# Half of the key tiles leave PSUM through ScalarE instead of VectorE in a fused decoder kernel

## What was changed

In every pair, the eviction of the keys of tiles 1 and 3 is issued by ScalarE, as an activation with the function Identity and the bias, in the same place of the step at which ScalarE evicts queries. Those of tiles 0 and 2 stay on VectorE. As two engines now finish key tiles, each has a semaphore of its own, and whoever waits for keys or for their bank waits on the one that applies.

```diff
--- before.py
+++ after.py
@@ -81,6 +81,10 @@
     ("fin", 0): ["st"] * 8, ("fin", 1): ["ln", "rst"], **{("fin", i): ["fx"] * FINISH[i] for i in (2, 4, 6, 8, 10, 12)},
 }
 FREED_BY = {"prep": "b3", "k": "kev", "q": "qev", "v": "vev", "z": "zb", "out": "xb", "fin": "ln"}
+
+
+def freed_by(task):
+    return "kea" if task.kind == "k" and task.tt % 2 else FREED_BY[task.kind]
 
 
 class Waits:
@@ -214,7 +218,7 @@
                 if t.bank:
                     p = tasks.index(t)
                     t.bankno = (128 + p) % 6
-                    t.bank_free = ("gemm", 128 + p - 6) if p < 6 else (FREED_BY[tasks[p - 6].kind], tasks[p - 6].at[FREED_BY[tasks[p - 6].kind]])
+                    t.bank_free = ("gemm", 128 + p - 6) if p < 6 else (freed_by(tasks[p - 6]), tasks[p - 6].at[freed_by(tasks[p - 6])])
                 self.step(t, 0, self.front)
                 self.inflight.append([t, 1])
             if 2 <= i < 10:
@@ -239,11 +243,11 @@
 
     def step(self, task, i, where):
         where.append((task, i))
-        for name in COUNTS.get((task.kind, i), ()):
+        for name in (["kea"] if (task.kind, i, task.tt % 2) == ("k", 1, 1) else COUNTS.get((task.kind, i), ())):
             self.cnt[name] = self.cnt.get(name, 0) + 1
             task.at[name] = self.cnt[name]
         if task.bank and i == task.free_at:
-            self.freed = (FREED_BY[task.kind], task.at[FREED_BY[task.kind]])
+            self.freed = (freed_by(task), task.at[freed_by(task)])
             self.bank_busy = False
         if i == task.nsteps - 1:
             task.done = True
@@ -416,13 +420,13 @@
         s_zero, s_b4 = sem("s_zero"), sem("s_b4")
         s_cu, s_t1, s_t2, s_y, s_xa = sem("s_cu"), sem("s_t1"), sem("s_t2"), sem("s_y"), sem("s_xa")
         s_b3, s_fold, s_vev, s_xb, s_fx = sem("s_b3"), sem("s_fold"), sem("s_vev"), sem("s_xb"), sem("s_fx")
-        s_zg, s_kev = sem("s_zg"), sem("s_kev")
+        s_zg, s_kev, s_kea = sem("s_zg"), sem("s_kev"), sem("s_kea")
         s_min, s_F, s_T, s_D, s_A, s_oz = (sem("s_" + k) for k in ("min", "F", "T", "D", "A", "oz"))
 
         s_st, s_prepA, s_g, s_oA = sem("s_st"), sem("s_prepA"), [sem("s_g%d" % g) for g in range(4)], sem("s_oA")
         s_prep, s_pj, s_out = sem("s_prep"), sem("s_pj"), sem("s_out")
         s_qk, s_m1, s_av = sem("s_qk"), sem("s_m1"), sem("s_av")
-        freed_sem = {"b3": s_b3, "kev": s_kev, "qev": s_qev, "vev": s_vev, "zb": s_zb, "xb": s_xb, "ln": s_ln}
+        freed_sem = {"b3": s_b3, "kev": s_kev, "kea": s_kea, "qev": s_qev, "vev": s_vev, "zb": s_zb, "xb": s_xb, "ln": s_ln}
 
         units = make_units()
         n = len(units)
@@ -445,6 +449,13 @@
 
             if no >= 0:
                 w.wait_ge(emptied[no % 4], no // 4 + 1)
+
+        def keys_in(w, jh, tt):
+
+            if tt % 2:
+                w.wait_ge(s_kea, at("k", jh, tt, "kea"))
+            else:
+                w.wait_ge(s_kev, at("k", jh, tt, "kev"))
 
         def normalized(w, tt):
 
@@ -699,7 +710,8 @@
             part(plan.front)
 
             w.wait_ge(s_xa, 32)
-            w.wait_ge(s_kev, 3)
+            w.wait_ge(s_kev, 2)
+            w.wait_ge(s_kea, 1)
             w.wait_ge(s_qev, 3)
             w.wait_ge(s_vev, 3)
             w.wait_ge(s_zb, 3)
@@ -739,7 +751,7 @@
                 u = s + 5
                 if 0 <= u < n:
                     jh, qt, b = units[u]
-                    w.wait_ge(s_kev, at("k", jh, b // 2, "kev"))
+                    keys_in(w, jh, b // 2)
                     w.wait_ge(s_qev, at("q", jh, qt, "qev"))
                     if u > 0:
                         w.wait_ge(s_E, u)
@@ -861,6 +873,13 @@
                             w.wait_ge(s_qk, 20 * (t.jh - 1))
                         e.activation(out=qT[:, buf, tl(t.tt)], in_=bank(t), func=AF.Identity, bias=bias3[:, buf, 2:3],
                                      scale=1.0).then_inc(s_qev, 1)
+                    elif t.kind == "k" and i == 1 and t.tt % 2 == 1:
+                        w.wait_ge(s_pj, t.at["pj"])
+                        w.wait_ge(s_b3, 2 * t.jh + 1)
+                        if t.jh >= 2:
+                            w.wait_ge(s_qk, 20 * (t.jh - 1))
+                        e.activation(out=kT[:, buf, tl(t.tt)], in_=bank(t), func=AF.Identity, bias=bias3[:, buf, 0:1],
+                                     scale=1.0).then_inc(s_kea, 1)
                     elif t.kind == "z" and i == 2:
                         w.wait_ge(s_zb, t.at["zb"])
                         e.activation(out=ez, in_=zb, func=AF.Exp, scale=-1.0).then_inc(s_ez, 1)
@@ -975,7 +994,8 @@
                         w.wait_ge(s_prep, 2 * t.jh + 2)
                         if t.jh >= 2:
 
-                            w.wait_ge(s_kev, at("k", t.jh - 2, 3, "kev"))
+                            keys_in(w, t.jh - 2, 2)
+                            keys_in(w, t.jh - 2, 3)
                             w.wait_ge(s_qev, at("q", t.jh - 2, 3, "qev"))
                             w.wait_ge(s_zb, at("z", t.jh - 2, 3, "zb"))
                             w.wait_ge(s_vev, at("v", t.jh - 2, 3, "vev"))
@@ -997,7 +1017,7 @@
                         w.wait_ge(s_zb, t.at["zb"])
                         w.wait_ge(s_zs, t.at["zs"])
                         e.tensor_tensor(out=gate(t.jh, t.tt), in0=zb, in1=ez, op=ALU.mult).then_inc(s_zg, 1)
-                    elif t.kind == "k" and i == 1:
+                    elif t.kind == "k" and i == 1 and t.tt % 2 == 0:
                         w.wait_ge(s_pj, t.at["pj"])
                         w.wait_ge(s_b3, 2 * t.jh + 1)
                         if t.jh >= 2:
```

## The computation

```python
z = jnp.einsum('bhqd,bhkd->bhqk', qb, kb) * inv_sqrt_d
mask = kpos < qpos
log_beta = jax.nn.log_sigmoid(z)
log_1m_beta = jnp.where(mask, log_beta - z, 0.0)
suffix = lax.cumsum(log_1m_beta, axis=3, reverse=True) - log_1m_beta
a = jnp.where(mask, jnp.exp(log_beta + suffix), 0.0)
o = jnp.einsum('bhqk,bhkd->bhqd', a.astype(vb.dtype), vb)
```

## Where the time went without the edit

| | |
|---|---|
| timed runs | 1073.85 and 1138.5 us, median 1106.18 |
| profiled execution | 1076.34 us; span of its slowest core 1074.8 us, the others 1069.5 to 1073.6 |
| TensorE busy over the span | 943.9 us (88%) |
| VectorE busy over the span | 906.8 us (84%) |
| ScalarE busy over the span | 779.0 us (72%) |
| 600 to 700 us: TensorE / VectorE / ScalarE busy | 89.66 / 97.34 / 95.19 us, granted clock 1.00 |

### Its profile

One profiled execution on the slowest core, in us unless ns is written; L12 is line 12 of the kernel. 1 busy time (PEld: TensorE's weight loads), 2 busy tenths in 40 slices (PEclk: granted clock), 3 DMA queues, 4 the chain that ended last, 5 costly groups with the idle time before them and its releaser, 6 DMA issues.

```text
span 1074.8 us, 19187 instructions; the slowest of 8 cores (1069.5 to 1074.8 us)
## 1 busy us (share of the span) xinstructions
PE 943.9 (88%) x6006; PEld 407.6 (38%) x6112; DVE 906.8 (84%) x1532; ACT 779.0 (72%) x935; POOL 100.1 (9%) x111
## 2 busy tenths in 40 slices
PE   1499999999999979989989989989999999998975
PEld 0145444344444434334334334334334334433322
DVE  1744868889858669999999999999999999889986
ACT  3036434246445259999999999999999999899973
POOL 0121311211354000000000000000000000000000
PEclk9689999999999999999999999999999999999988
DMA  9999853752430012020020020020020022000113
GB/s 240 262 199 223 163 191 118 236 176 79 111 66 1 1 20 41 1 40 1 2 40 1 1 41 2 1 40 2 2 40 2 1 40 20 2 1 1 79 79 157
DMA packets 20466, 73.13 MB, mean 68 GB/s; under 512 B 4240, under 2 KB 4240, under 8 KB 19472
## 3 DMA queue, kind: packets, MB, share of 16 engines
q1 hardware_dynamic: 11088, 48.83, 13.2%
q0 software_dynamic: 9280, 23.07, 12.7%
HBM read 84.47 MB, written 8.39 MB: 86 GB/s over the span
## 4 chain that ended last, share of the span: by engine, by line
PE 53%; issue 14%; ACT 13%; DVE 13%; DMA 5%; DVEq 0%; SPq 0%; ACTq 0%
PE ps L684 16%; PE ps L646 9%; PE ps L591 5%; DMA xn_sb<-modT 5%; ACT scratch_sb L909 5%; PE ps L725 4%; PE ps L734 4%; ACT scratch_sb L894 4%; PE ps L752 3%; PE ps L597 3%; PE ps L713 3%; PE ps L655 2%; PE ps L758 2%; DVE scratch_sb L1145 2%; ACT scratch_sb L899 1%
## 5 line engine op out<-in xcount | busy, mean ns | idle before, releaser
L909 ACT ACTIVATE scratch_sb<-ps 128x2048 bf16<-128x2048 f32 (+1 forms) x160 | 275.1, 1720 | 31.2 <-PE ps L758 23.5
L646 PE MATMUL ps<-xn_sb,wch_sb 128*128 128x512 bf16 x750 | 179.5, 380 | 17.0 <-DVE scratch_sb L1012 7.2
L1139 DVE TENSOR_TENSOR scratch_sb<-scratch_sb 128x2048 bf16<-128x2048 bf16 (+1 forms) x160 | 177.7, 1111 | 5.2 <-ACT scratch_sb L894 5.0
L684 PE MATMUL ps<-xn_sb,scratch_sb 128*128 128x512 bf16 x746 | 171.9, 379 | 1.2
L894 ACT ACTIVATE scratch_sb<-ps 128x1024 bf16<-128x1024 f32 (+1 forms) x160 | 152.0, 950 | 14.0 <-PE ps L734 13.1
L899 ACT ACTIVATE scratch_sb<-scratch_sb 128x1024 bf16<-128x1024 bf16 (+1 forms) x160 | 158.1, 988 | 0.0
L1123 DVE TENSOR_SCALAR scratch_sb<-scratch_sb 128x2048 bf16<-128x2048 bf16 (+1 forms) x160 | 101.5, 634 | 25.2 <-ACT scratch_sb L909 24.4
L646 PEld LDWEIGHTS ps<-xn_sb,wch_sb 128*128 128x128 bf16 x768 | 72.7, 98 | 109.8 <-issue 30.1
L684 PEld LDWEIGHTS ps<-xn_sb,scratch_sb 128*128 128x128 bf16 x768 | 74.6, 98 | 88.3
L1145 DVE TENSOR_TENSOR scratch_sb<-scratch_sb 128x1024 bf16<-128x1024 bf16 (+1 forms) x160 | 100.8, 630 | 0.3
L1127 DVE TENSOR_TENSOR scratch_sb<-scratch_sb 128x1024 bf16<-128x1024 bf16 (+1 forms) x160 | 100.8, 630 | 0.1
(11 more groups left out here) (92 smaller groups left out, 1131.5 us busy)
## 6 DMA issues: line engine op xcount, KB each, us to landing
xn_sb<-modT SPq DMA_DIRECT2D x48, 512.0 KB, 5.6
xT_sb<-modT SPq DMA_DIRECT2D x16, 512.0 KB, 14.3
wch_sb<-wB POOLq DMA_DIRECT2D x16, 512.0 KB, 6.9
scratch_sb<-wA POOLq DMA_DIRECT2D x12, 512.0 KB, 21.8
outT<-xT_sb SPq DMA_DIRECT2D x3, 2048.0 KB, 6.4
xT_sb<-xT SPq DMA_DIRECT2D x2, 2048.0 KB, 13.4
wch_sb<-wA POOLq DMA_DIRECT2D x4, 512.0 KB, 14.9
xT_sb<-xT SPq DMA_DIRECT2D x2, 1024.0 KB, 11.4
```

Of the source, the lines that this page charges most:

```text
L646: m = e.matmul(bank(t), lhsT=wch[:, buf, kc, g * 128:(g + 1) * 128], rhs=xn[:, t.tt, kc, :], start=(kc == 0), stop=(kc == 7))
L684: i = e.matmul(ps[:, (4 * k + gi) % 6, :], lhsT=WCH(j)[:, kc, g * 128:(g + 1) * 128], rhs=xn[:, tt, kc, :], start=(kc == 0), stop=(kc == 7))
L909: e.activation(out=Xb[:, u % NX, :, :, c0:TT].rearrange("p a b c -> p (a b) c"), in_=ps[:, 0:4, c0:TT], func=AF.Exp, scale=0.125).then_inc ...
L1139: e.tensor_tensor(out=Xs, in0=Xs, in1=Pb[:, s % 2, None, :, c0s:TT].to_broadcast([128, 2, 2, TT - c0s]), op=ALU.mult).then_inc(s_A, 1)
```

## Expected

The prediction took no single engine as the limit in attention. A quarter of ScalarE's added 11.2 us, about 3 us, on a base of 1075 us gave 1078 us, with a range of 1067 to 1092 us.

## Timing with the edit

Change in run time: +0.8%.

| | before | after |
|---|---|---|
| timed, median | 1074.15 us | 1083.55 us |
| ratio, after to before | | 1.008, 95% interval 1.0067 to 1.0092 |
| span of the slowest core | 1074.8 us | 1082.0 us |
| VectorE busy | 906.8 us | 896.4 us |
| ScalarE busy | 779.0 us | 788.0 us |

VectorE did 10.4 us less, ScalarE 9.0 us more, and the kernel took 0.8% longer, which is 8.6 us of 1074.15. (Disturbed executions, near 1130 to 1190 us, are left out of all the ratios but not of the medians, so a ratio is not quite the quotient of two medians.)

What follows compares the result with a forecast made beforehand.

Steps and rivals of the forecast that it cites:

- that no engine was the limit alone: Attention, 600 to 700 us: VectorE busy 97.34 us, ScalarE 95.19, TensorE 89.66, with the chain passing between them every few microseconds.
- that the tiles kept on VectorE were those on the chain: Evictions of tiles 2 and 0, at 601 and 645 us, lie on the chain; those of tiles 3 and 1 do not.
- that the saving falls where VectorE has slack: Sixteen evictions of 744 ns leave VectorE, 11.9 us in all, mostly where it has slack soon after.
- where the addition falls: ScalarE's added evictions fall just ahead of its exponential at L909, in a step already holding a gate's logarithm.
- that a quarter of ScalarE's added work would reach the end: Of sixteen evictions at 702 ns on ScalarE, 11.2 us, about 3 us were to lengthen the kernel.
- the discount: Short ScalarE waits for TensorE and VectorE's weight-folding stretches should take up most of the added 11.2 us.
- that the stretches in which VectorE folds weights would take up a part: Stretches of weight folding on VectorE, with ScalarE's short waits, should take up most of ScalarE's added 11.2 us.
- The strongest way to the other side: VectorE's 97% is the real limit over a pair; the whole 11.9 us come off, giving about 1063 us; no separate chance.

## Looking back

### Why the direction was right and the size was not

**The main cause.** The moved evictions stand on ScalarE just ahead of its large exponential (2048 columns, one per unit of attention), in steps in which ScalarE was already the engine that the others waited for. Each takes 0.57 us of its queue, that exponential starts 0.56 or 0.57 us later at each of 15 moved evictions, and nothing gives it back. A pair of heads goes from 79.0 to 80.2 us, twice 0.57, and the kernel from 1074.15 to 1083.55 us, ratio 1.008. With an operation of that size (0.61 us) added to ScalarE alone, and VectorE evicting every key as before, a pair took the same 80.2 us on the cores with an undisturbed clock, and the kernel 1086.07 us.

**Right: that no engine was the limit alone, and that the tiles kept on VectorE were those on the chain.** In the pair from 600 to 660 us the chain of waits ran through VectorE's evictions of tiles 0 and 2 and not through those of tiles 1 and 3. Cutting VectorE's evictions from 512 to 16 columns, which leaves the other keys out, shows it on the chip: on tiles 1 and 3 the kernel took 1074.49 us (ratio 0.9994), on tiles 0 and 2 it took 1072.11 us (0.9962).

**Right: that the saving falls where VectorE has slack.** Its busy time fell by 10.4 us over the span, and its waits for ScalarE's large exponential rose from 17.0 to 32.4 us between 430 and 960 us. With only the cut of its evictions of tiles 1 and 3 to 16 columns, and nothing added to ScalarE, they rose to 23.0 us and the time stayed.

**Right: where the addition falls.** It was said to fall just ahead of ScalarE's large exponential, in a step with a gate's logarithm. It does: logarithm at 624.46 us, eviction at 624.98, exponential at 625.55. What this costs was judged wrongly.

**Wrong: that a quarter of ScalarE's added work would reach the end, about 3 us of 11.2.** This is the step that failed. The ratio gives 8.6 us. Sixteen slots of 0.57 us are 9.1 us, so nearly all came through. The term had two errors of opposite sign. The price was taken from the duration, 702 ns, where the eviction holds up the queue only until the next instruction starts, 0.57 us. And the discount, by far the larger error, was wrong in its reason: ScalarE's short waits for TensorE were counted as slack that takes the addition up. They hardly shrank. Between 430 and 960 us on core 0, where thirteen evictions added 7.4 us to ScalarE's queue, the waits ahead of its two exponentials that read PSUM came to 29.6 us before and 28.7 after (L909 and L894 of the kernel before are L928 and L913 after):

```profile
ACT scratch_sb L909 <- PE ps L758: 16.2, 22, 1.3
ACT scratch_sb L894 <- PE ps L734: 6.7, 10, 2.2
ACT scratch_sb L909 <- PE ps L752: 6.7, 7, 1.3
```

```profile
ACT scratch_sb L928 <- PE ps L770: 16.2, 21, 1.3
ACT scratch_sb L928 <- PE ps L764: 7.1, 7, 1.6
ACT scratch_sb L913 <- PE ps L746: 5.4, 8, 2.2
```

The reason is that the TensorE work that ends such a wait had itself been started by ScalarE. The chain of the kernel after shows it at one place, from the moved eviction (L881) over the large exponential (L928), a gate's exponential (L891) and the smaller exponential (L913) to TensorE:

```profile
625.09 0.05 ACT scratch_sb L881
...
625.55 0.29 ACT scratch_sb L928
...
627.31 0.44 ACT scratch_sb L891
...
627.83 1.04 ACT scratch_sb L913
...
629.22 0.38 PE ps L725
```

TensorE's wait for ScalarE at L725 went from 0.55 to 0.99 us there, and the work that it starts has no gap over 0.16 us up to what ends ScalarE's next wait. That wait lasted 0.84 us in both kernels, and the exponential behind it started at 631.05 us before and at 637.86 after. When the head of such a stretch moves, ScalarE's wait at its end moves with it and doesn't shrink. This was followed through the trace at one place; the constant lag between the moved evictions and the totals above agree with it.

**Wrong: that the stretches in which VectorE folds weights would take up a part.** They took up nothing. VectorE folded from 594.9 to 610.7 us in the kernel before, and over that stretch the exponentials of the kernel after lagged by 6.23 or 6.24 us throughout. A part came back only where VectorE was relieved on the chain: with tiles 0 and 2 moved instead, the two evictions cost 0.57 and 0.45 us, and 0.45 and 0.21 came back within three units; a pair took 79.4 us. One of these stands in the folding (601 us) and the other outside it (645 us), so the folding is not what made the difference.

**The strongest way to the other side** was that VectorE's 97% was the real limit and that all 11.9 us would come off. The cut of VectorE's evictions alone on tiles 1 and 3 refutes it, at 1074.49 us.

**Not the cause: the later release of the PSUM bank.** In the changed kernel TensorE's projections waited 2.8 us in six waits for the eviction on ScalarE. The loss of a pair is the same, 79.0 to 80.2 us, where VectorE evicts every key and frees its bank as before and ScalarE gets an added operation instead. Where the release comes later still, with the eviction behind the exponential, the kernel takes 1101.86 us and those waits are 23.1 us.

### What to carry to other kernels

Where two engines are both above 90% busy and take turns on the chain, balancing their totals says little. Ask of each instruction that moves whether it lies on the chain where it is, and what stands right behind it where it goes: the same move took 0.8% more time with one pair of tiles and 0.5% less with the other. Even that gain was not made in the steady part, where a pair of heads became 0.4 us longer (79.0 to 79.4), but mainly at the start of attention, as told below. As far as this kernel shows, idle time of an engine counts as slack only if what ends it was not started by that engine; and price an in-order engine's instruction by start to start, not by its duration.

### What the runs showed that was not expected

- Most of what moving tiles 0 and 2 gained was not in the steady part. One key eviction stood on VectorE behind eight normalizations (4.89 us), and the next projection waited 2.48 us for it. Moving tiles 0 and 2 to ScalarE shortened the way from the first exponential to the second from 5.4 to 7.1 us to 3.1 us, on every core.
- A wait of about 2.5 us can leave TensorE at 1.2 GHz, or not. After the same wait of 2.48 us for the same eviction the next eight matmuls ran at a clock of 1.00 in 1.89 us in the kernel before, and at 0.54 (1.2 GHz for nearly all of it) in 3.36 us in the kernel after, core 0 in both. Of the 16 cores of both kernels, six (two before, four after) took 3.29 to 3.53 us for these eight matmuls, and ten took 1.89. This is the difference between the 5.4 and the 7.1 us from the first exponential to the second; it lies ahead of the 15 steps, which don't contain it. On core 0 TensorE had been busy 8.63 of the 10 us up to the start of that wait in both kernels, at a clock of 1.00; why the clock then fell in one and not in the other stays open.
- Small differences between the cores in one run (79.0 or 80.2 against 81.4 us for a pair) went together, where it was looked at, with such stretches of lower clock inside the pair.
